# A layer on eight cores: when weights are loaded beside DMA transposes and behind other work

**Profiler page.** The page is one execution under the profiler, slowest core; times in us unless marked ns, Lnnn a source line. Parts: engine busy times, 40 slices in busy tenths (PEclk is TensorE's granted clock), DMA queues, the critical chain, the costliest instruction groups (busy, mean ns, idle before and its releaser), DMA issues.

```text
span 2739.6 us, 100414 instructions; the slowest of 8 cores (2721.9 to 2739.6 us)
## 1 busy us (share of the span) xinstructions
PE 2472.7 (90%) x41981; PEld 2036.7 (74%) x41981; DVE 1507.1 (55%) x3321; ACT 1130.3 (41%) x3023; POOL 804.9 (29%) x1229
## 2 busy tenths in 40 slices
PE   2689999999999999999999995459999999999998
PEld 1467787877878787787778774447887888888876
DVE  2556777676777767777676762123443443343433
ACT  1356565665656566665656651011121121111111
POOL 3324445444544545444444443000000000000000
PEclk9679999999999999999999998579999999999999
DMA  9712122222212222222222223951111111111110
GB/s 167 110 40 58 47 65 60 65 57 53 72 47 67 58 65 61 57 64 51 62 58 65 57 49 75 170 107 44 56 41 43 56 44 40 56 44 42 54 44 25
DMA packets 241246, 170.88 MB, mean 62 GB/s; under 512 B 192672, under 2 KB 214304, under 8 KB 240800
## 3 DMA queue, kind: packets, MB, share of 16 engines
q1 hardware_dynamic: 213728, 133.03, 19.4%
q0 software_dynamic: 27072, 31.43, 7.9%
HBM read 116.91 MB, written 33.55 MB: 55 GB/s over the span
## 4 chain that ended last, share of the span: by engine, by line
PE 80%; DMA 6%; POOL 4%; issue 4%; ACT 2%; another core or an unknown queue 2%; DVE 1%; SPq 1%; POOLq 0%; ACTq 0%; DVEq 0%
PE f_ps L2232 6%; PE f_ps L2236 6%; PE m_ps L779 2%; PE m_ps L599 2%; PE m_ps L722 2%; PE m_ps L439 2%; PE f_ps L2283 2%; PE f_ps L2307 2%; PE f_ps L2275 2%; PE f_ps L2299 2%; PE f_ps L2291 2%; PE m_ps L539 2%; PE m_ps L695 2%; PE m_ps L571 2%; PE m_ps L447 2%
## 5 line engine op out<-in xcount | busy, mean ns | idle before, releaser
L2232 PE MATMUL f_ps<-f_wd,f_aT 128*128 128x512 bf16 x704 | 159.5, 383 | 29.9 <-DMA f_wd<-w_fd 29.1
L2368 ACT ACTIVATE f_ob<-f_h 128x1024 f32<-128x1024 f32 x32 | 33.9, 1058 | 344.6 <-DVE f_h L2443 344.6
L2570 POOL TENSOR_TENSOR f_st<-f_st,f_rm 128x1 f32<-128x1 f32 x32 | 17.7, 554 | 524.3 <-DVE f_st L2422 524.3
L2236 PE MATMUL f_ps<-f_wd,f_aT 128*128 128x512 bf16 x704 | 157.2, 379 | 0.0
L2576 POOL TENSOR_TENSOR f_st4b<-f_st4b,f_rm 128x1 f32<-128x1 f32 x32 | 17.5, 548 | 464.5 <-DVE f_st4b L2456 464.5
L2232 PEld LDWEIGHTS f_ps<-f_wd,f_aT 128*128 128x128 bf16 x704 | 67.9, 98 | 107.6 <-issue 33.5
L2236 PEld LDWEIGHTS f_ps<-f_wd,f_aT 128*128 128x128 bf16 x704 | 68.8, 98 | 83.2
L599 PE MATMUL m_ps<-m_wqkv,m_uT 128*128 128x512 bf16 x264 | 69.2, 409 | 42.4 <-DMA m_uT<-m_xsb 42.4
L2221 PE MATMUL f_ps<-f_fT,f_wg 128*128 128x128 bf16 x1024 | 64.0, 222 | 37.8 <-DMA f_fT<-f_xsb 37.8
L2440 DVE TENSOR_TENSOR f_h<-f_ps,f_h 128x512 f32<-128x512 f32 x32 | 22.1, 691 | 131.7 <-PE f_ps L2232 131.7
L2443 DVE TENSOR_TENSOR f_h<-f_ps,f_h 128x512 f32<-128x512 f32 x32 | 22.2, 692 | 129.8 <-PE f_ps L2236 129.8
(11 more groups left out here) (482 smaller groups left out, 8054.7 us busy)
## 6 DMA issues: line engine op xcount, KB each, us to landing
m_xb<-xe SPq DMA_DIRECT2D x33, 512.0 KB, 4.3
m_xr<-xe SPq DMA_DIRECT2D x32, 512.0 KB, 3.7
h1scr<-m_xr SPq DMA_DIRECT2D x32, 512.0 KB, 3.0
f_h<-h1scr SPq DMA_DIRECT2D x32, 512.0 KB, 4.3
out<-f_ob SPq DMA_DIRECT2D x32, 512.0 KB, 2.9
f_wd<-w_fd POOLq DMA_DIRECT2D x2, 2816.0 KB, 100.5
f_wg<-w_fg POOLq DMA_DIRECT2D x5, 1024.0 KB, 41.9
f_wu<-w_fu POOLq DMA_DIRECT2D x5, 1024.0 KB, 48.4
```

What stands on the lines that cost most here:

```text
L2232: t = pe.matmul(D0[:], aT[n % 2][:, fc, :], wd[:, fc, 0:512], start=(fc == 0), stop=(fc == NFC - 1))
L2236: t = pe.matmul(D1[:], aT[n % 2][:, fc, :], wd[:, fc, 512:1024], start=(fc == 0), stop=(fc == NFC - 1))
```

**Starting point.**

- three runs: 2740.28, 2749.58 and 2751.12 us; median 2749.58
- the profiled execution's own time: 2740.87 us
- its span, core 0 (the slowest): 2739.6 us
- spans of the cores: 2721.9 to 2739.6 us
- busy: PE, DVE, ACT, POOL: 2472.7, 1507.1, 1130.3, 804.9 us
- granted clock of PE, mean of core 0: 0.951 of full speed
- mixer, from the first instruction to POOL's first one of the second program: 0 to 1696.37 us

**Computes.**

```
u = rms_norm(h, norm_mix_g[layer])
proj = u @ w_in[layer] + b_in[layer]
...
y_attn = sliding_window_sink_attention(q, k, v, attn_sinks[layer])
y_rwkv = rwkv7_time_mix(p_rwkv, ...)
merged = (gates[..., :D_MODEL] * (y_attn @ w_br_attn[layer])
          + gates[..., D_MODEL:] * (y_rwkv @ w_br_rwkv[layer]))
h = h + merged @ w_o[layer]
f = rms_norm(h, norm_ffn_g[layer])
h = h + (jax.nn.silu(f @ w_ffn_gate[layer]) * (f @ w_ffn_up[layer])) @ w_ffn_down[layer]
```

**Change tried.** The change is in several parts, and in the order of all of them.

**Memory.** An arena RA holds `wqkv` and `wfm`, arenas U1 to U6 hold mixer tiles (`xb`, `grow`, `pf`, `xsb`, `KK`, `Mm`, `TA`, `PT`, `Pb`, `qT`, `A`, two of `uT` and more) that are used no more once the head and preparation of tile 32 are done. The feed-forward weights wg0 to wg4 and wu0 to wu3, its gain row, the first tile of h and its transpose are put there.

```diff
+        RA = sb0("RA", [128, 20736], BF16)
...
+        f_wg = [v3(RA[:, 4096 * g:4096 * g + 4096], 512) for g in range(5)]
+        f_wu = [v3(u.bitcast(BF16), 512) for u in (U1[:], U2[:], U3[:], U6[:, 0:2048])]
```

```diff
-                t = pool.dma_start(out=wgate[:, :, 0:512], in_=w_gate.rearrange("(c p) n -> p c n", p=128)[:, :, 0:512])
-                t.then_inc(s_M_init_wgate0, 16)
...
+                    n = i + 2
+                    if n <= 0:
+
+                        t = pool.dma_start(out=wgate[:, :, 0:512], in_=w_gate.rearrange("(c p) n -> p c n", p=128)[:, :, 0:512])
+                        t.then_inc(s_late0_wgate0[n % 1], 16)
...
+                        for c in range(8):
+                            t = pe.transpose(X[:].bitcast(BF16)[:, c * 128:(c + 1) * 128], xsb[:, c * 128:(c + 1) * 128], identb)
+                        t.then_inc(s_headp_pe, 1)
```

**End of the mixer.** At i = 32 POOL issues nine feed-forward pieces ahead of its own work, and waits between pairs:

```diff
                 for i in range(-2, 34):
+                    n = i + 0
+                    if n >= 32 and n <= 32:
+
+                        pool.wait_ge(s_atm_yT[(n) % 2], dma_at(n, 1))
+                        t = pool.dma_start(out=f_wg[0][:], in_=w_fg.rearrange("(c p) n -> p c n", p=128)[:, :, 0:512])
+                        t.then_inc(s_ffb_wg0[n % 1], 16)
+
+                        t = pool.dma_start(out=f_wu[0][:], in_=w_fu.rearrange("(c p) n -> p c n", p=128)[:, :, 0:512])
+                        t.then_inc(s_ffb_wu0[n % 1], 16)
+
+                        pool.wait_ge(s_ffb_wg0[(n) % 1], dma_at(n, 32, 1))
+                        t = pool.dma_start(out=f_wg[1][:], in_=w_fg.rearrange("(c p) n -> p c n", p=128)[:, :, 512:1024])
+                        t.then_inc(s_ffb_wg1[n % 1], 16)
...
+                        pool.wait_ge(s_ffb_wg3[(n) % 1], dma_at(n, 32, 1))
+                        t = pool.dma_start(out=f_wg[4][:], in_=w_fg.rearrange("(c p) n -> p c n", p=128)[:, :, 2048:2560])
+                        t.then_inc(s_ffb_wg4[n % 1], 16)
```

```diff
                         if n == 1:
-                            pe.wait_ge(s_F_init_wg4, 16)
+                            pe.wait_ge(s_F_init_wd0, 16)
...
+                        for fc in range(0, 11):
+                            t = pe.matmul(D0[:], aT[n % 2][:, fc, :], wd[:, fc, 0:512], start=(fc == 0), stop=(fc == NFC - 1))
...
+                        if n == 1:
+                            pe.wait_ge(s_F_init_wd1, 16)
...
+                        for fc in range(11, 22):
+                            t = pe.matmul(D0[:], aT[n % 2][:, fc, :], wd[:, fc, 0:512], start=(fc == 0), stop=(fc == NFC - 1))
+                        t.then_inc(s_down_pe, 1)
```

**Order.** In both loops every engine's list has a new order of the same work. The step tables show little of it:

```diff
-SEQY_PE = order_of("y0", "y1", "var", "vT", "g2p")
...
+SEQY_PE = order_of("y1", "var", "vT", "g2p")
```

More of the change, by code:

```diff
@@ new lines, in m_pe @@
+                        if n <= 1:
+                            pe.wait_ge(s_late3_wbr[(n) % 1], dma_at(n, 1, 1))
+                        if n >= 32:
+                            pe.wait_ge(s_seqy_dve, at(SEQY_DVE, n, 1, "yg"))
+                        for c in range(0, 4):
+                            for kc in range(4):
+                                t = pe.matmul(D1[:, (c - 0) * 128:(c - 0 + 1) * 128], wbr[:, kc, c * 128:(c + 1) * 128], yTr[n % 2][:, kc, :], start=(kc == 0), stop=(kc == 3))
@@ new lines, in m_pe @@
+                        t.then_inc(s_merge_pe, 1)
+                    n = i + 1
+                    if n >= 0 and n <= 32:
+                        pe.wait_ge(s_pre_pool, at(PRE_POOL, n, 0, "invb"))
+                        for c in range(4):
+                            t = pe.transpose(R0[:, c * 128:(c + 1) * 128], Mm[:, c, :], cst[:, C_ID:C_ID + 128])
+                        t.then_inc(s_pre_pe, 1)
+                    n = i - 1
+                    if n >= 1:
+                        pe.wait_ge(s_merge_dve, at(MERGE_DVE, n, 1, "t00"))
+                        if n <= 1:
+                            pe.wait_ge(s_late4_wgate1[(n + 1) % 1], dma_at(n + 1, 2, 1))
+                        for c in range(4, 8):
+                            for kc in range(8):
+                                t = pe.matmul(D0[:, (c - 4) * 128:(c - 4 + 1) * 128], wgate[:, kc, c * 128:(c + 1) * 128], uT[n % 4][:, kc, :], start=(kc == 0), stop=(kc == 7))
+                        t.then_inc(s_merge_pe, 1)
@@ L698, in m_pe @@
                     if n >= 0 and n <= 32:
+                        pe.wait_ge(s_pre_act, at(PRE_ACT, n, 0, "V"))
+                        for q in range(2):
+                            for c in range(4):
+                                for j in range(2):
+                                    sl = slice(64 * j, 64 * j + 64)
+                                    t = pe.matmul(R0[sl, q * 256 + c * 64:q * 256 + (c + 1) * 64], Nst[sl, q, c, :], Ast[sl, q, c, :], start=True, stop=True)
                         pe.wait_ge(s_pre_dve, at(PRE_DVE, n, 0, "Pa2"))
@@ L1535, in m_dve @@
                         t.then_inc(s_seqy_dve, 1)
+                    n = i + 1
+                    if n >= 1 and n <= 32:
+                        dve.wait_ge(s_atm_dve, at(ATM_DVE, n, 1, "max7"))
+                        t = dve.tensor_tensor(out=sm[:, 1, 4:8], in0=sm[:, 0, 4:8], in1=rows[:, RA_SK + 4:RA_SK + 8], op=ALU.add)
+                        t.then_inc(s_atm_dve, 1)
+                    n = i + 0
+                    if n >= 1 and n <= 32:
                         dve.wait_ge(s_seqy_dve, at(SEQY_DVE, n, 1, "yn2"))
@@ new lines, in f_pe @@
+                        if n >= 2:
+                            pe.wait_ge(s_ffn_dve, at(FFN_DVE, n - 1, 1, "act4"))
+                        for c in range(0, 4):
+                            for kc in range(8):
+                                t = pe.matmul(FU0[:, (c - 0) * 128:(c - 0 + 1) * 128], f_wu[0][:, kc, (c - 0) * 128:(c - 0 + 1) * 128], fT[n % 2][:, kc, :], start=(kc == 0), stop=(kc == 7))
+                        t.then_inc(s_ffn_pe, 1)
+                        if n >= 2:
+                            pe.wait_ge(s_ffn_dve, at(FFN_DVE, n - 1, 1, "silu5"))
@@ new lines, in f_pe @@
+                        t.then_inc(s_ffn_pe, 1)
+                        pe.wait_ge(s_ffn_dve, at(FFN_DVE, n, 1, "silu0"))
+                        for c in range(8, 12):
+                            for kc in range(8):
+                                t = pe.matmul(FG0[:, (c - 8) * 128:(c - 8 + 1) * 128], f_wg[2][:, kc, (c - 8) * 128:(c - 8 + 1) * 128], fT[n % 2][:, kc, :], start=(kc == 0), stop=(kc == 7))
+                        t.then_inc(s_ffn_pe, 1)
+                        pe.wait_ge(s_ffn_dve, at(FFN_DVE, n, 1, "act0"))
@@ L2222, in f_pe @@
+                        t.then_inc(s_ffn_pe, 1)
+                        pe.wait_ge(s_ffn_dve, at(FFN_DVE, n, 1, "act1"))
+                        for c in range(12, 16):
+                            for kc in range(8):
+                                t = pe.matmul(FU1[:, (c - 12) * 128:(c - 12 + 1) * 128], f_wu[3][:, kc, (c - 12) * 128:(c - 12 + 1) * 128], fT[n % 2][:, kc, :], start=(kc == 0), stop=(kc == 7))
                         t.then_inc(s_ffn_pe, 1)
```

1704 lines of the change are left out of this document (940 added, 764 removed).

**Predicted.** TensorE's own time was taken as the bound (80% of the chain), so only its idle time could be won: −38 − 5 − 13 = −56 us, span 2739.6 to about 2684; with 8.7 added, median 2693 us (2645 to 2738).

**After the run.** The edit saved 1.6% of the run time.

The changed kernel takes 2703.16 us (median; 2702.38 to 2703.55) where the kernel before, beside it, takes 2749.22: a ratio of 0.984, 95% interval 0.981 to 0.986. In some executions the cores of one die run at a lower granted clock and the time is longer (one of the changed kernel's four, 2823.26 us); these are left out, and where a trace shows it the other die's cores are read. Forecast were 2693 us (2645 to 2738), faster. In the profiled executions the slowest spans are 2739.6 and 2701.1 us: **38.5 us** less where the sum said 56.

What follows compares the result with a forecast made beforehand.

Steps and rivals of the forecast that it cites:

- the sum: Whole span: transition −38, start −5, mixer order −13, feed-forward loop 0, together −56 us.
- The transition: Mixer's end into the feed-forward program: nine of twelve gate and up pieces issued earlier, −38 us (−50 to −25).
- The forecast's own course: Transition timeline: POOL free at 1699, mixer ends 1743, tile 2's transpose lands 1774, its groups end about 1808.
- tile 2's transpose takes the place that tile 1's had: Second program's start: transpose issued 15.9 us after it, landing 14.5 us later, at 1774.
- The start: First iterations: PE transposes and later-issued weight pieces, −5 us (−10 to +8).
- `wfm` still bounds at 55: Preamble: the wfm load remains the start's chain, so PE starting some 10 us sooner is worth 0.
- the waits for qT: Second and third iterations: 4.01 us on the chain and the same again, won less half of one piece.
- The order: Mixer iterations 1 to 31: Mm and qT waits go (−34), inverse-norm wait comes (+20); −13 taken (−34 to +30).
- The feed-forward loop: Feed-forward tiles: PE's own time, matmuls unchanged by the new order, 0 us.
- C: Mixer: inverse norm bounds every iteration, some 3 us of wait, about 2820 us; chance 0.06, milder form 0.07.
- B: Start, order and POOL's block: start wins nothing, order trades waits, pieces take 7.5 us; about 2720 us, chance 0.2.
- A: POOL's block at the mixer's end is cheap: pieces take 4.1 us, mixer ends at 1726; 2665 us, chance 0.12.

Runs made afterwards that it cites:

- experiment 7: Changed kernel with the last mixer tile's four variance matmuls ahead of its output projection instead of behind: 2695.7 us, ratio 0.9818.
- Experiments 3 and 4: Changed kernel with the eight later-issued weight pieces back in POOL's preamble: 2709.29 us; changed kernel with the first two tiles transposed by DMA again: 2705.57 us.
- experiment 6: Iterations of both kernels sorted by granted clock; also the kernel before with only POOL's KK product moved ahead of the ropes: 2783.27 us, ratio 1.014.

**Why the prediction came out as it did.**

The direction, the stages and the place of the new wait were as forecast; the span missed by 17.5 us. The median missed by 10 only, and that is luck: the 8.7 us that were added for the distance of median and profiled execution were not there after (0.8 us).

- **The transition, mis-sized: −38 forecast, −18.2 measured.** POOL reached the block at 1624.68, 18.7 earlier than before, as start and order gave. The forecast's own course, set back by their 18 us, has tile 2's groups done at 1790; they were at 1808.50. Three terms make up the lateness: POOL's block took 58.6 us instead of 55.2 (+3.4); from m0 to the second program it was 55.1 instead of 44 (**+11**); from there to tile 2's transposed input 39 instead of 30.4 (+8.6). After that it went some 3 us faster than forecast.
  The +11 was a mistake of reading. The 43.1 us were taken from a row of the old order, with an addition for the clock alone. The new order has the variance behind the output projection, as it stands in the code of the change, and experiment 7 gives 8.0 us for it.
  The +8.6: "tile 2's transpose takes the place that tile 1's had" took its landing from the run before, 14.5 us, the median of three. It was issued 4 us later and took 18.9 with 5.5 MB of down weights beside it. The run before had the nearer row: of its three, two ran beside gate and up pieces (14.5 and 14.0 us), and the third, issued at 1788.09 beside the down weights, took 18.3.
- **The start: −7.8, right in sign, wrong in cause.** "`wfm` still bounds at 55" failed: it lands at 48.2, since the pieces that are issued later no longer share the DMA engines. Experiments 3 and 4 show which part does it: by tile 4's q projection the late pieces give 5.3 of 6.7 us, the PE transposes none. The forecast's own source, the waits for qT, did end, but the chain took 6.5 us of keys' transpose in their place.
- **The order: −12.5, right in size by luck.** The forecast reckoned it from idle time, and there it failed. Both waits went, as forecast. But the wait at the inverse norm is 1.1 us and not 0.65: POOL's power took 2.48 us beside DVE's scan, and the sum had 1.73. With 0.4 at the merge sum, PE's idle time an iteration rose by 0.12 us. Its busy time fell by 0.57 (45.94 to 45.37), and that is the clock, which the forecast put at nothing: an iteration that lost it was busy for 46.8 us, one that kept it for 45.2 (experiment 6), and 13 of 28 at 1.6 us are 0.7 an iteration. Why waits of the same length at L432 leave the clock alone was not settled.
- **The feed-forward loop:** 29.15 us a tile, as forecast; the down weights' wait went from 29.1 to none.
- **The rivals.** C, the inverse norm as the bound of every iteration, came as a wait of 1.1 us, 0.5 above the forecast: far from the 2.3 at which it decides. B's time did not come, but parts of its reasons did: the order traded wait for wait, POOL's block took 3.4 us longer (B had 4), and one transpose met the weights at the start. What B did not see is the clock and `wfm`'s sooner landing. A did not come: the pieces took 12 to 14 us a pair, as in the forecast.

On the Trainium skill's figure, 2.0 us and the bytes at 436 GB/s (page "DMA: Bandwidth & Descriptors", section "Anatomy of one DMA — SWDGE (gpsimd) path"): an estimate by it gives about 9 us for a pair, counted in the bf16 bytes that land, and the rows show 11.8 to 13.8 for the pairs after the first, with eight cores loading at once; the measurement decides. The weights are read as f32, twice the bytes; counted so, an estimate by the same figure is 11.6 us a pair and 6.8 a piece, near the rows, so that the disagreement which the forecast saw may lie in the bytes that it counted. No run here takes that apart from the eight cores' sharing.
